# First layer's modulation vectors: weights stationary on TensorE, in three groups, instead of silu(c) stationary and VectorE folds

### What is the reference?

```python
silu_c = jax.nn.silu(c)[:, None, :]
silu_cc = jax.nn.silu(c_ctx)
for i in range(DEPTH):
    sh_a, sc_a, g_a, sh_m, sc_m, g_m = jnp.split(silu_c @ mod_w[i] + mod_b[i], 6, axis=-1)
    h_lat = modulate(x_lat, norm_mix_g[i], sh_a, sc_a)
    csh_a, csc_a, cg_a, csh_m, csc_m, cg_m = jnp.split(silu_cc @ mod_w[i] + mod_b[i], 6, axis=-1)
    h_ctx = modulate(x_ctx, norm_mix_g[i], csh_a, csc_a)
    ...                                            # mixer; layer 0: fourier_mixer
    x_lat = x_lat + g_a * y_lat
    x_lat = x_lat + g_m * sq_relu_mlp(modulate(x_lat, norm_mlp_g[i], sh_m, sc_m), mlp_w1[i], mlp_w2[i])
    ...                                            # the same for x_ctx with the c... vectors
```

### Which lines change?

Three groups of layer 0's tiles now go through TensorE: the mixer's shift and scale (16 tiles, 8 loads), its gate (8 tiles, 4 loads of two row blocks each), and the MLP's shift and scale (16 tiles, 8 loads). Each 128x128 block of `mod_w[0]` is the weight of a matmul whose moving operand is two columns of silu(c), and the result is a column in PSUM; the row copies and transposes are gone. Group 1 stands after every second Fourier product, group 2 after the first four output panels. The MLP's gate stays with VectorE's folds, which begin in the MLP.

```diff
+FIRST_GROUPS = [(0, 2 * KT, 1), (2 * KT, KT, 2), (3 * KT, 2 * KT, 1)]
+FIRST_LOADS = [(g, range(k, k + n)) for g, (_, _, n) in enumerate(FIRST_GROUPS) for k in range(0, KT, n)]
+FIRST_AT = [sum(of < g for of, _ in FIRST_LOADS) for g in range(4)]
+FIRST_COLS = 2 * KT * P
...
-    tiles = [(0, t) for part in ("shift_m", "gate_m") for t in range(LATER_FIRST[part], LATER_FIRST[part] + KT)]
+    tiles = [(0, t) for t in range(5 * KT, MOD_TILES)]
...
-    take("first", [(0, 4)])
-    take("four0", enumerate([2, 2, 2, 2, 1, 1, 1, 1]))
...
-        silu_c = sb("silu_c", [P, KT, 32])
+        silu_c = sb("silu_c", [P, KT, 2])
...
-        mod_ps = psum[4]
+        first_ps = psum[4:7]
...
-                    block(0, "w0 w1 w2 m1 w3 m1 w4 w5 m1 w6 m1 w7 m1")
+                    block(0, "w0 w1 w2 m3 w3 w4 w5 w6 m1 w7 m1")
...
-            load_first(range(KT, FIRST_UNITS))
+            load_first(range(FIRST_AT[1], FIRST_AT[2]))
...
+            load_first(range(FIRST_AT[2], FIRST_AT[3]))
             sp.wait_ge(s("c_all"), 16)
             spread_c()
-            for n in range(len(LATER_FIRST) * KT // MOD_PAIR // 2):
-                load_mod(next(mod_units))
             load_mlp(0)
...
-            def copy_first_rows(g):
-                act.wait_ge(s("first_used"), KT * (g + 1))
-                act.activation(first_rows[:, :], mod_ps[:, 0:FIRST_PART], ACT.Copy).then_inc(s("mod_rows_in"), 1)
...
-                for j in range(4):
-                    ins = pe.matmul(mod_ps[32 * j:32 * (j + 1), 0:FIRST_PART], silu_c[:, u, :],
-                                    first_raw[n % FIRST_RING][:, j * FIRST_PART:(j + 1) * FIRST_PART],
-                                    start=(u == 0), stop=(u == KT - 1))
+                for i, k in enumerate(ks):
+                    for t in range(tiles):
+                        w = slice((i * tiles + t) * P, (i * tiles + t + 1) * P)
+                        ins = pe.matmul(first_ps[g][:, 2 * t:2 * t + 2], first_raw[n % FIRST_RING][:, w], silu_c[:, k, :],
+                                        start=(k == 0 and t == 0), stop=(k == KT - 1 and t == tiles - 1))
                 ins.then_inc(s("first_used"), 1)
...
-                    mod_unit(n, 1)
+                    if n % 2:
+                        first_unit(FIRST_AT[1] + n // 2)
                 t = t0 + 4 * KT + 2
                 for m in range(4):
                     panel_product(n0 + m, t + m, H_hi, H_lo, slice(0, TOK), ready=lambda k: pe.wait_ge(s("four_lo"), k + 1))
-                    if m == 0:
-                        turn_first(1)
+                    for u in (2 * m, 2 * m + 1):
+                        first_unit(FIRST_AT[2] + u)
...
+                if name == "mlp0":
+                    first_read(2)
...
-                dve.wait_ge(s("mod_turned"), g + 1)
-                turned_tiles = mod_ps[:, 0:FIRST_PART].rearrange("p (t j r) -> p j t r", t=FIRST_PART // P, j=4)
...
+                t, tiles, _ = FIRST_GROUPS[g]
+                dve.wait_ge(s("first_used"), FIRST_AT[g + 1])
+                m = mod[0][:, t:t + tiles, :]
+                bias = vcols("mod_b_lo", t, tiles).rearrange("p (m o) -> p m o", o=1).to_broadcast([P, tiles, 2])
+                dve.tensor_tensor(m, first_ps[g][:, 0:2 * tiles].rearrange("p (m s) -> p m s", s=2), bias,
+                                  ALU.add).then_inc(s("mod_sum"), 1)
...
-                mod_folds("first", 0)
```

More of the change, by code:

```diff
@@ L395 @@
 MOD_STEPS = {}
-LATER_FIRST = {"shift_m": 3 * KT, "gate_m": 5 * KT}
 def place_mods():
-    tiles = [(0, t) for part in ("shift_m", "gate_m") for t in range(LATER_FIRST[part], LATER_FIRST[part] + KT)]
+    tiles = [(0, t) for t in range(5 * KT, MOD_TILES)]
     tiles += [(layer, t) for layer in range(1, DEPTH) for t in range(MOD_TILES)]
@@ L508, in build_program @@
         mod_prod = sb("mod_prod", [P, D])
-        c_rows = sb("c_rows", [2 * KT, P], over=at["mod_prod"] + 4 * FIRST_PART)
+        c_rows = sb("c_rows", [2 * KT, P], over=at["mod_prod"])
         mod_end = base
@@ L525, in build_program @@
         assert base <= at["mod_prod"]
-        first_rows = sb("first_rows", [P, FIRST_PART], over=at["mod_prod"])
         g_late = sb("g_late", [P, KT, TOK], over=at["g_hi"])
@@ L721, in build_program @@
         mod_w = a["mod_t"].rearrange("l (t p) k -> l p t k", p=P)
-        first_w = a["mod_w"][0].rearrange("(k p) (t c) -> k p t c", p=P, t=3 * 2)
-        first_t = [slice(0, 2), slice(2, 5, 2)]
+        first_w = a["mod_w"][0].rearrange("(k p) c -> p k c", p=P)
         c_store = nc.dram_tensor("silu_rows", [2 * D], F32).ap()
@@ L774, in load_mod @@
                 if n < MOD_RING:
-                    sp.wait_ge(s("first_used"), FIRST_UNITS)
+                    sp.wait_ge(s("first_used"), len(FIRST_LOADS))
                 else:
@@ L849, in load_first @@
                         sp.wait_ge(s("first_used"), n - FIRST_RING + 1)
-                    sp.dma_start(first_raw[n % FIRST_RING][:, :].rearrange("p (t c) -> p t c", t=2),
-                                 first_w[n % KT][:, first_t[n // KT], :]).then_inc(s(f"first_in{n % FIRST_RING}"), 16)
+                    g, ks = FIRST_LOADS[n]
+                    t, tiles, _ = FIRST_GROUPS[g]
+                    sp.dma_start(first_raw[n % FIRST_RING][:, :].rearrange("p (k c) -> p k c", k=len(ks)),
+                                 first_w[:, ks.start:ks.stop, t * P:(t + tiles) * P]).then_inc(s(f"first_in{n % FIRST_RING}"), 16)
             load_vectors([0])
@@ L1004, in _ @@
             pool.memset(eps[:, 1:2], EPS * EPS).then_inc(s("const"), 1)
-            pool.memset(silu_c[:, :, :], 0.0).then_inc(s("const"), 1)
-            pool.wait_ge(s("const"), 4)
+            pool.wait_ge(s("const"), 3)
             pool.affine_select(out=ident[:, :], in_=ident[:, :], compare_op=ALU.not_equal, fill=1.0,
@@ L1174, in boundary @@
                 root(name, LAT, 0)
-                if name == "mlp0":
-                    act.wait_ge(s("mod_folded"), folds_through(0, 4 * KT - 1))
                 act.wait_ge(s("scales_mix" if name.startswith("mix") else "scales_mlp"), layer + 1)
@@ L1227, in first_fourier @@
                 ins.then_inc(s("vec"), 1)
-                copy_first_rows(0)
                 act.wait_ge(s("four_raw"), 2 * KT)
@@ L1256, in first_fourier @@
                     split_hi(PLAN.at["four0"]["panel"] + n)
-                copy_first_rows(1)
             def fourier(name, streams):
@@ L1888, in first_products, with first_unit @@
                         norm_sum(*norm)
[L1890 to L1896, removed]
+            def first_unit(n):
+                g, ks = FIRST_LOADS[n]
+                tiles = FIRST_GROUPS[g][1]
                 pe.wait_ge(s(f"first_in{n % FIRST_RING}"), 16 * (n // FIRST_RING + 1))
-                for j in range(4):
-                    ins = pe.matmul(mod_ps[32 * j:32 * (j + 1), 0:FIRST_PART], silu_c[:, u, :],
-                                    first_raw[n % FIRST_RING][:, j * FIRST_PART:(j + 1) * FIRST_PART],
-                                    start=(u == 0), stop=(u == KT - 1))
-                ins.then_inc(s("first_used"), 1)
[L1904 to L1909, removed]
+                for i, k in enumerate(ks):
[3 more added lines that the diff above has]
+                                        start=(k == 0 and t == 0), stop=(k == KT - 1 and t == tiles - 1))
+                ins.then_inc(s("first_used"), 1)
             def column_sums(dst, squares, n_tok, parts=1):
@@ L2136, in mlp @@
                         half_outputs(p0 + n, t0 + n, G_hi, G_lo, "mix1")
-            pe.wait_ge(s("const"), 5)
+            pe.wait_ge(s("const"), 4)
             pe.wait_ge(s("first_vec_in"), 16 * FIRST_VECTORS)
@@ L2155, in _ @@
             for u in range(KT):
-                mod_unit(u, 0)
+                first_unit(u)
                 if u == KT - 1:
@@ L2171, in _ @@
                     first_rows_product(n)
-            turn_first(0)
             first_fourier()
@@ L2872, in boundary @@
                 lat, con = slice(0, LAT), slice(LAT, TOK)
-                def folds(m):
-                    return {"mlp0": ("four0", m), "mix1": (("mlp", 0, BLOCKS - 1), KT + m)}.get(name, (None, m))
                 def gated(m, streams):
@@ L2895, in boundary @@
                         add_square(name, TOK, m - 1)
-                    mod_folds(*folds(m))
+                    if name == "mix1":
+                        mod_folds(("mlp", 0, BLOCKS - 1), KT + m)
                 split_lo_at(n0 + 4 + AHEAD)
@@ L2899, in boundary @@
                 add_square(name, TOK, 3)
-                mod_folds(*folds(4))
                 for m in range(5, KT):
@@ L2964, in mod_folds @@
                     dve.wait_ge(s(f"mod_in{n % MOD_RING}"), 16 * (n // MOD_RING + 1))
-                    dve.wait_ge(s("c_all"), 16 * (2 + (stage[1] if stage[0] == "mlp" else 0)))
+                    dve.wait_ge(s("c_all"), 16 * (2 + stage[1]))
```

(13 more changed lines are left out.)

### What does the profiler show before the change?

The page is one execution under the profiler, slowest core; times in us unless marked ns, Lnnn a source line. Parts: engine busy times, 40 slices in busy tenths (PEclk is TensorE's granted clock), DMA queues, the critical chain, the costliest instruction groups (busy, mean ns, idle before and its releaser), DMA issues.

```text
span 2011.8 us, 31051 instructions
## 1 busy us (share of the span) xinstructions
PE 1921.9 (96%) x11602; PEld 1684.5 (84%) x11602; DVE 1531.0 (76%) x2619; ACT 1018.4 (51%) x1721; POOL 22.5 (1%) x40
## 2 busy tenths in 40 slices
PE   6889999999999999999999777999999999999998
PEld 4687888889787888888888667999999999997886
DVE  3689888887667758777777588788887667876796
ACT  5353323245666656232333577655555546655685
POOL 0200000000000000000000100000000000000000
PEclk9999999999999999999999899999999999999999
DMA  7936455541211234557675220677645555426795
GB/s 291 321 119 232 165 209 188 188 168 48 84 64 63 67 112 139 169 186 244 236 244 158 58 73 27 227 268 261 207 135 189 168 169 168 134 67 236 260 354 195
DMA packets 265319, 346.67 MB, mean 172 GB/s; under 512 B 24167, under 2 KB 234962, under 8 KB 263778
## 3 DMA queue, kind: packets, MB, share of 16 engines
q1 hardware_dynamic: 265186, 344.90, 51.2%
HBM read 343.81 MB, written 1.06 MB: 171 GB/s over the span
## 4 chain that ended last, share of the span: by engine, by line
PE 75%; DVE 10%; ACT 6%; issue 5%; SPq 1%; DMA 1%; DVEq 0%; ACTq 0%
PE bank L1847 23%; PE bank L1848 23%; PE bank L1849 23%; PE bank L2663 2%; DVE w_lo L2818 2%; PE bank L2653 1%; ACT p_raw L1401 1%; ACT p_raw L1389 1%; DVE p_all L3297 1%; ACT norm L1157 1%; ACT w_hi L1064 1%; ACT mp_raw L1569 1%; DVE x L2886 1%; DVE neg_max L3306 1%; DVE norm L2844 1%
## 5 line engine op out<-in xcount | busy, mean ns | idle before, releaser
L2818 DVE TENSOR_TENSOR w_lo<-w_raw,w_hi 128x1024 fp32r<-128x1024 f32 x449 | 545.6, 1221 | 51.6 <-ACT w_hi L1064 24.9
L1064 ACT ACTIVATE w_hi<-w_raw 128x1024 fp32r<-128x1024 f32 x350 | 368.0, 1053 | 381.7 <-PE bank L1849 371.2
L1847 PE MATMUL bank<-h_hi,w_hi 128*128 128x512 f32 (+3 forms) x1360 | 466.9, 343 | 14.7 <-DVE w_lo L2818 8.6
L1848 PE MATMUL bank<-h_lo,w_hi 128*128 128x512 f32 (+3 forms) x1360 | 460.3, 338 | 0.0
L1849 PE MATMUL bank<-h_hi,w_lo 128*128 128x512 f32 (+3 forms) x1360 | 459.9, 338 | 0.0
L1847 PE MATMUL bank<-g_hi,w_hi 128*128 128x256 f32 (+1 forms) x1216 | 401.6, 330 | 7.2 <-DVE g_lo L3351 3.6
L1848 PE MATMUL bank<-g_lo,w_hi 128*128 128x256 f32 (+1 forms) x1216 | 399.6, 329 | 0.0
L1849 PE MATMUL bank<-g_hi,w_lo 128*128 128x256 f32 (+1 forms) x1216 | 399.5, 329 | 0.0
L1847 PEld LDWEIGHTS bank<-h_hi,w_hi 128*128 128x128 f32 x1360 | 257.9, 190 | 50.5 <-DVE w_lo L2818 10.8
L1849 PEld LDWEIGHTS bank<-h_hi,w_lo 128*128 128x128 f32 x1360 | 258.1, 190 | 27.7
L1848 PEld LDWEIGHTS bank<-h_lo,w_hi 128*128 128x128 f32 x1360 | 258.2, 190 | 26.4 <-issue 0.3
(11 more groups left out here) (535 smaller groups left out, 2832.0 us busy)
## 6 DMA issues: line engine op xcount, KB each, us to landing
w_raw<-in_mlp_w SPq DMA_DIRECT2D x128, 1024.0 KB, 5.4
mod_raw<-in_mod_t SPq DMA_DIRECT2D x80, 1024.0 KB, 7.3
w_raw<-in_w_expert_gate SPq DMA_DIRECT2D x34, 512.0 KB, 4.7
w_raw<-in_w_expert_up SPq DMA_DIRECT2D x34, 512.0 KB, 5.8
w_raw<-in_w_expert_down SPq DMA_DIRECT2D x17, 1024.0 KB, 5.7
first_raw<-in_mod_w SPq DMA_DIRECT2D x16, 1024.0 KB, 5.9
w_raw<-in_diff_w_qkv SPq DMA_DIRECT2D x12, 1024.0 KB, 5.2
w_raw<-in_fourier_w SPq DMA_DIRECT2D x8, 1024.0 KB, 7.9
```

Of the source, the lines that this page charges most:

```text
L1064: act.activation(split_panel(W_hi[n % RING], n), raw_panel(n), ACT.Copy).then_inc(s("w_hi"), 1)
L1847: pe.matmul(dst, w_hi, r_hi, start=start, stop=False)
L1848: pe.matmul(dst, w_hi, r_lo, start=False, stop=False)
L2818: dve.tensor_tensor(split_panel(W_lo[n % RING], n), raw_panel(n), split_panel(W_hi[n % RING], n).bitcast(F32), ALU.subtract).then_inc(s("p ...
```

### What were the times without the change?

| | before |
|---|---|
| time, median of 3 | 2016.28 us |
| the profiled execution's own time | 2013.53 us |
| its span | 2011.8 us |
| TensorE busy | 1921.9 us (96%) |
| VectorE busy | 1531.0 us (76%) |
| ScalarE busy | 1018.4 us (51%) |
| mean DMA rate | 172 GB/s |
| chain that ended last | TensorE 75%, VectorE 10%, ScalarE 6% |

### What was expected?

The prediction took TensorE as the limit, or close to it, in the first 140 us. Terms of +20, +7 and +10 us gave +37 us, taken as +32 us for roughly counted idle time: 2048 us, range 2026 to 2068.

### Faster or slower?

The kernel now needs 4.4% more time.

The changed kernel took 2103.27 us (median of 4 runs, 2101.44 to 2105.19) against 2015.65 us before: a ratio of 1.044, 95% interval 1.0426 to 1.0455. It is slower by 88 us; the forecast was 2048 us, with 2068 us as the upper end.

The account below looks back on a forecast made before the run.

Parts of the forecast that it names:

- direction: Whole kernel: slower with chance 0.86, faster 0.08, within 0.3% 0.06.
- the price of a pass: New units on TensorE: 0.13 us a pass, or about 0.11 without the last drain; 32 passes, say 3.8 us a unit.
- +20 us up to the first Fourier product: First group: eight units at 3.8 instead of 1.0 us, 22 us more, less about 2 us for row copy and transposes.
- +7 us in the Fourier stage: Second group: four new units of 3.8 us instead of eight old ones of 1.0 us.
- +10 us among the panels: Third group, first four panels: eight units of 3.8 us, 30 us, less 20 us of TensorE idle time they can fill.
- lowered from +37 to +32 us: Whole sum: part of the +37 us should be absorbed in idle time counted only roughly, so +32 us was taken.
- The strongest way to the other side: Two-column passes overlap the wide matmuls and the third group lies wholly in VectorE's old waits: 2005 us; faster had chance 0.08.

### Why was the prediction wrong?

The main cause: the new two-column matmuls cost twice. They are 20 units of 1 MB with 16 float32 matmuls each; a matmul leaves two records, here called passes, so they add 640 passes to a TensorE that was idle for only 3 us between the first of them (16.98 us) and the sum for the MLP's norm (205.55 us). And where they stand the granted clock fell to its lower level, half, for much of the time: it was 0.67 on average over that stretch. The runs split the loss of 88 us so. With 112 moving columns instead of two (110 of them zeros), and the same passes, the kernel took 2046.7 us instead of 2103.3, at a clock of 0.85 or more in every window of 20 us up to 240 us, so 57 us belong to the clock. With nearly all of the passes left out it took 1994.0 us, so 53 us more belong to the passes at a mostly full clock. The rest of the change, without them, is a gain of 21 us against the kernel before. 57 + 53 - 21 = 89 us; the 1 us over 88 is a different median of the kernel before, 2014.7 us beside these runs and 2015.7 us beside the changed kernel.

**What was right: direction, and the price of a pass at full clock.** The prediction took 0.11 to 0.13 us a pass from the kernel's own one-column matmuls, so 3.6 to 4.2 us for a unit of 32. A unit measured 3.71 us where the clock was nearly always full. The Trainium skill, "TensorE: Matmul & The Clock Gate", section "LDWEIGHTS (loading the stationary operand)", gives the load time as the number of columns over 1.2 GHz; for 128 columns that is an estimate of 107 ns. At full clock the pace of the passes in the trace comes near it (3.71 us over 32 passes, 116 ns), at the lower clock it doesn't (6.82 us over 32, 213 ns).

**The step that failed: the clock was taken as it was before.** The price of a pass came from a burst of eight, at a granted clock of 0.99, and the sum set the wide matmuls between the units at their old pace; it has no term for the clock, which measured 57 us. The trace of the kernel before held the other price too: the same one-column matmuls, 30 us after that burst, took 0.21 us a pass at a clock of 0.50, instead of 0.13 (windows of these matmuls alone: length, TensorE and weight-load busy us with records, clock, DMA, GB/s).

```profile
1112.50:1116.00 3.50, 1.05 (x8) 0.97 (x8) 0.99 0.61 130
1144.00:1146.00 2.00, 1.25 (x6) 1.16 (x6) 0.50 0.00 0
```

In the changed kernel the window from 20 to 40 us was granted 0.50. TensorE had no idle time in the 9 us before the clock fell: the transposes of the input, up to 16.98 us, were followed by 64 two-column passes in a row. At that clock a unit takes 6.82 us, a record of a 256-column matmul 0.22 us instead of 0.12, and one of 512 columns, among the panels, 0.43 instead of 0.23 us. The two lines below, of the changed kernel and of the one with 112 columns (line, shapes, records | busy us, mean ns of one), say how much falls to the passes themselves.

```profile
L1884 PE MATMUL bank<-silu_c,first_raw 128*128 128x2 f32 x640 | 100.3, 293 | 0.0
```

```profile
L1890 PE MATMUL bank<-silu_c,first_raw 128*128 128x112 f32 x640 | 73.7, 275 | 0.0
```

That is 27 us of the clock's 57. By the start of the sum for the MLP's norm (205.55 us against 152.82 with 112 columns) the difference is 53 us, and TensorE's idle time up to there is the same within 1 us (12.7 and 13.2 us), so the other 26 us there are the matmuls that stand between the units. The last 4 of the 57 us lie behind that point and are not accounted for. A busy share of 20.00 of 20 us told nothing of this; the clock column did.

The same page of the Trainium skill, part 1, "The HAM clock gate", says that a gate passes only a share of the clock's pulses to the array, by how busy it was, with 1.2 and 2.4 GHz as its two states. The trace agrees in the two paces, 0.43 and 0.23 us of a 512-column record. As what brings the lower state back that page of the Trainium skill, in "HAM oscillation", names idle gaps. That is not what happened here, since TensorE's records leave no gap in the window at 0.50.

**The terms by stage, read at full clock.** The forecast was +20 us up to the first Fourier product, +7 us in the Fourier stage and +10 us among the panels, then lowered from +37 to +32 us for idle time that was counted only roughly. With 112 columns, where the clock is full for most of the time, the first Fourier product started at 60.26 us instead of 45.05, 15.2 us later; the Fourier stage took 28.6 us in both kernels; and from the first panel to the sum for the norm it took 63.95 us instead of 46.90, 17.1 us more. The sum, 32.3 us, is the forecast's, but partly by luck: the first two terms came out 5 and 7 us lower, and the third 7 us higher. The idle time of TensorE that units could fill lay elsewhere than the sum had it. In the first two stages, for which the sum had none, TensorE had been idle for 6.3 us (from 15.00 us on) and 4.7 us, of which 3.1 and 0 us are left with 112 columns. Among the panels, for which it had 20 us, TensorE had been idle for only 6.7 us (busy 40.22 of 46.90 us). The time of that kernel, 2046.7 us, is close to what was predicted for the change itself, 2048 us; that agreement is of a kernel whose clock stayed up, not of the change.

**The strongest way to the other side** was that two-column passes would overlap with the wide matmuls around them and the third group would lie wholly in VectorE's old waits, for 2005 us. They did not overlap: at the lower clock a unit's passes started at 31.81 us and the next wide matmul at 38.49 us, the whole 6.7 us later. The relief of VectorE is real: without the passes the kernel takes 1994.0 us, and the norm's sum comes at 101.29 instead of 120.55 us. But eight units of 3.7 us between four panels, on the one engine that each panel needs, use it up: with 112 columns that sum comes at 152.82 us.

**Other suspects.** The new order of the loads and the folds moved into the MLP stay in the kernel with the passes left out, which is 21 us faster than the one before. So together with what the change takes away they are no loss; what each of them costs or gives alone is not shown.

### What carries over to other kernels?

Here matmuls with a fresh 128x128 float32 weight and two moving columns took 3.7 us of TensorE per 1 MB at full clock, 32 passes that 110 further columns made no longer (3.72 us). The same product with the small operand as the weight and 512 columns moving, four groups of 32 columns side by side, took about 1.0 us. In this kernel, where TensorE sets the pace, the second form was worth its row copy and transposes: even with the clock up the first was 32 us slower. When a change puts other work into a stage, price the neighbours too: read the granted clock beside every row that a price is taken from, and ask whether it will hold with the new mix. Where few-column passes can't be avoided, padding the moving operand with zero columns, as long as the passes get no longer, is a cheap trial; here it gave back 57 us and left the kernel 32 us slower than the one before.

### What did the hardware show that I had not expected?

TensorE that is busy without a break by its records can be granted the lower clock: 0.50 from 20 to 40 us with 95 records in 20.00 us of 20. Adding work made it faster: with 112 columns instead of two, 110 of them zeros, the clock in that window was 1.00 and the program 57 us shorter. With 32 columns the answer differed by stage: 0.74 and 0.80 in two windows of the row stage, but 0.67 in two windows among the panels, as with two. The weight loads follow the clock as the moving columns do: one load's record lasted 333 ns on average from 20 to 40 us, at 0.50, and 192 ns from 62 to 64 us, at 1.00; the two-column passes took 213 ns at the lower level and 116 ns at the upper.
